# Two blocks of mixers on one core: the order of the opening steps, of the delta-rule helpers and of one gain load

### What does this kernel compute?

```python
x = first_block(...)      # 2 x hybrid_layer, then rms_norm with final_norm_g
x = second_block(x, ...)  # 2 x (swiglu, hybrid_mixer, swiglu), then rmsnorm

# hybrid_layer: proj = rms_norm(x, g) @ w_in; attention, convolution, retention;
#   x + (sum_i sigmoid(gate_i) * (branch_i @ w_branch_i)) @ w_out
# hybrid_mixer: the same frame, with two attentions (mla, fox) and a gated delta rule:
def chunk_gated_delta_rule(q, k, v, g, beta):        # chunks of 64 tokens, 8 heads
    k_beta = k * beta[..., None]
    m = jnp.where(strict, einsum(k_beta, k) * decay_mat, 0.0)
    t_inv = triangular_solve(eye + m, eye)
    w = t_inv @ (k_beta * jnp.exp(gc)[..., None])    # "weighted keys"
    u = t_inv @ v_beta
    qk = einsum(q, k) * decay_mat
    k_dec = k * jnp.exp(gc[..., -1:] - gc)[..., None]
    state0 = zeros                                   # scan over the chunks
    v_new = u_c - w_c @ state
    o_c = q_c @ state + qk_c @ v_new
    state = state * gl + einsum(k_c, v_new)
```

### What was edited?

It does six things. The memset of the delta state moves from the first state step to the earlier `small_values2`. In VectorE's list the fourth N (the scaling of the second 128 rows) moves behind two convolution steps and one D (QK of the first unit). In GpSimd's list each K moves from before its unit to behind it. The load of the final gain goes ahead of the next layer's first piece instead of its third. The opening list is reordered, and sixteen 128x128 matmuls on the identity, whose result is not used, are put into it (`warm_up`). In the first block, the rule that picks the ring slot of each piece breaks ties in another way.

```diff
--- before.py
+++ after.py
@@ -260,11 +260,11 @@
         "FAAWDAAAADFWADFWDFWDFDWDDDFWDDFWDAFDWADAFWADAAFWDADADDDAFAAAFDDAAAFDADAADAAADAAADADAXX"
     ),
     "DVE": (
-        "WMWMCWCCWCCMCCWMWCCCNQNDNNCCDWDWDWFDAAFWDAWDAWDAWDAWDAADDDWADWDADWADWDWDXWDXDDXWXXXDXWADADWDAWDA"
+        "WMWMCWCCWCCMCCWMWCCCNQNDNCCDNWDWDWFDAAFWDAWDAWDAWDAWDAADDDWADWDADWADWDWDXWDXDDXWXXXDXWADADWDAWDA"
         "WDDADDADAADFDAFDDAFXFXFXFXXFXF"
     ),
     "POOL": (
-        "MNNUUKDDDDDKDDDDDKDDXDDDKDDDDDFFXFF"
+        "MNNUUDDDDDKDDDDDKDDXDDDKDDDDDKFFXFF"
     ),
 }
 
@@ -392,7 +392,9 @@
 
             ways = [placed(pieces, n, shift, since) for shift in range(n) for since in range(n, len(pieces))
                     if first[pieces[since]] not in mixer]
-            return min((w for w in ways if w), key=lambda w: w[:2])[2]
+
+            ways = ways if blk else ways[::-1]
+            return min((w for w in ways if w), key=lambda w: (w[0], w[1] if blk else round(w[1], 1)))[2]
 
         self.slot = places(self.pieces, RING)
         self.high = places(self.split, HIGHS)
@@ -453,9 +455,9 @@
 
 
 FIRST = [("sq", 0, 0), ("sq", 0, 1), ("xt", 0, 0, 0), ("xt", 0, 0, 1), ("rs", 0, 0), ("sq", 0, 2), ("xt", 0, 1, 0),
-         ("sq", 0, 3), ("rs", 0, 1), ("xt", 0, 1, 1), ("rn", 0, 0), ("sh", ("in", 0)), ("xm", 0, 0, 0), ("xm", 0, 0, 1),
-         ("nl", 0, 0, 0), ("nl", 0, 0, 1), ("rn", 0, 1), ("sl", ("in", 0)), ("dh", 0), ("sh", ("in", 1)),
-         ("xm", 0, 1, 0), ("xm", 0, 1, 1), ("sl", ("in", 1)), ("nl", 0, 1, 0), ("nl", 0, 1, 1), ("dh", 1)]
+         ("sq", 0, 3), ("rs", 0, 1), ("xt", 0, 1, 1), ("rn", 0, 0), ("xm", 0, 0, 0), ("xm", 0, 0, 1),
+         ("nl", 0, 0, 0), ("nl", 0, 0, 1), ("rn", 0, 1), ("warm",), ("sh", ("in", 0)), ("xm", 0, 1, 0), ("xm", 0, 1, 1),
+         ("sl", ("in", 0)), ("dh", 0), ("sh", ("in", 1)), ("nl", 0, 1, 0), ("nl", 0, 1, 1), ("sl", ("in", 1)), ("dh", 1)]
 SETUP_AFTER = {("d", 1): 0, ("d", 3): 1, ("d", 4): 2, ("d", 5): 3, ("d", 6): 4}
 
 
@@ -1061,7 +1063,7 @@
             def head(L, before):
 
                 for n, piece in enumerate(PLANS[L[0]].pieces[:RING]):
-                    if n == 2 and L == (1, 0):
+                    if n == 0 and L == (1, 0):
                         load_gain(before)
                     if n == 2 and before is None:
                         load_tables()
@@ -1182,6 +1184,12 @@
                 w = weights_split(L, first, KD, 256)[0]
                 for _ in range((7, 11)[i]):
                     pe.matmul(bank_of(L, first)[:, 0:256], w[:, 0, 0:P], w[:, 1], start=True, stop=True)
+
+
+            def warm_up(L):
+                acc = bank_of(L, ("d", 0))
+                for _ in range(16):
+                    pe.matmul(acc[:, 0:P], ident, ident, start=True, stop=True)
 
 
             def h_ready(L, m, t):
@@ -1726,6 +1734,7 @@
                     mm.then_inc(setup_pe.sem, 1)
 
             parts["set"] = parameters_turned
+            parts["warm"] = warm_up
             pe.wait_ge(setup_const.sem, 16)
             pe.wait_ge(setup_gain.sem, 16)
             pe.transpose(bank[3][:, 0:8], par_rows[0:8, 0, :], ident[0:8, 0:8]).then_inc(setup_pe.sem, 1)
@@ -2352,6 +2361,7 @@
                 stt(z_abs[:, :, :], z[:, :, :], -1.0, z[:, :, :], ALU.mult, ALU.max).then_inc(z_done.sem, 1)
 
             def small_values2(L):
+                dve.memset(d_S, 0.0).then_inc(state_zero.sem, 1)
                 dve.wait_ge(*zlog_done(L, 1))
                 stt(log_f[:, :, :], z[:, :, 0:8], 0.0, z_log[:, :, 0:8], ALU.min, ALU.subtract)
                 link(stt(dgate[:, :, :], z[:, :, 8:16], 0.0, z_log[:, :, 8:16], ALU.max, ALU.add))
@@ -2485,7 +2495,6 @@
             def d_x1(L, t, c):
                 step = ("X1", t, c)
                 if (t, c) == (0, 0):
-                    dve.memset(d_S, 0.0).then_inc(state_zero.sem, 1)
                     dve.wait_ge(*state_zero(L, 1))
                 rows = slice(64 * c, 64 * c + 64)
                 for par_ in range(2):
```

### What does the profiler show before the change?

One profiled execution on the slowest core, in us unless ns is written; L12 is line 12 of the kernel. 1 busy time (PEld: TensorE's weight loads), 2 busy tenths in 40 slices (PEclk: granted clock), 3 DMA queues, 4 the chain that ended last, 5 costly groups with the idle time before them and its releaser, 6 DMA issues.

```text
span 2062.3 us, 36493 instructions
## 1 busy us (share of the span) xinstructions
PE 2004.9 (97%) x15589; PEld 1812.7 (88%) x15589; DVE 1326.4 (64%) x1734; ACT 906.9 (44%) x1282; POOL 191.1 (9%) x218
## 2 busy tenths in 40 slices
PE   6999999999989999899999999999999999999998
PEld 6999989999978889799988888888897999888887
DVE  4675684674877778754536877777777545357775
ACT  4544444444444446553423444444455543324443
POOL 0200013000100001400101000000014011110000
PEclk9999999999999999999999999999999999999999
DMA  6455455455556655333324666566553333235663
GB/s 221 144 167 177 165 168 172 156 163 164 174 157 191 184 184 169 103 115 112 103 83 138 186 187 186 169 195 186 186 177 113 104 123 101 85 123 164 190 197 133
DMA packets 347737, 320.41 MB, mean 155 GB/s; under 512 B 9932, under 2 KB 317753, under 8 KB 347577
## 3 DMA queue, kind: packets, MB, share of 16 engines
q1 hardware_dynamic: 345800, 317.60, 48.7%
q10 hardware_dynamic: 1776, 0.48, 0.1%
HBM read 317.01 MB, written 1.05 MB: 154 GB/s over the span
## 4 chain that ended last, share of the span: by engine, by line
PE 93%; DVE 2%; ACT 2%; issue 1%; DMA 1%; POOL 1%; SPq 0%; DVEq 0%; POOLq 0%; ACTq 0%
PE banks L1132 18%; PE banks L1133 17%; PE banks L1134 17%; PE banks L1196 16%; PE banks L1195 7%; PE banks L1127 6%; PE banks L1605 3%; PE banks L1153 3%; ACT ring_high L1743 1%; DVE ring_low L2061 1%; PE banks L1198 1%; PE banks L1336 1%; PE banks L1323 1%; DMA ring<-in_w_in 1%; PE banks L1332 0%
## 5 line engine op out<-in xcount | busy, mean ns | idle before, releaser
L2061 DVE TENSOR_TENSOR ring_low<-ring,ring_high 128x2048 fp32r<-128x2048 f32 x284 | 659.1, 2322 | 356.0 <-ACT ring_high L1743 354.3
L1743 ACT ACTIVATE ring_high<-ring 128x2048 fp32r<-128x2048 f32 x284 | 542.3, 1911 | 223.5 <-PE banks L1134 176.7
L1196 PE MATMUL banks<-hT_low,ring_high 128*128 128x512 f32 x1376 | 475.0, 396 | 0.0
L1132 PE MATMUL banks<-hT_low,ring_high 128*128 128x256 f32 x1408 | 409.2, 291 | 0.0
L1134 PE MATMUL banks<-hT_low,ring_low 128*128 128x256 f32 x1408 | 398.1, 283 | 0.0
L1133 PE MATMUL banks<-hT_low,ring_high 128*128 128x256 f32 x1344 | 380.5, 283 | 0.0
L1195 PE MATMUL banks<-hT_low,ring_low 128*128 128x256 f32 x1204 | 335.8, 279 | 0.0
L1196 PEld LDWEIGHTS banks<-hT_low,ring_high 128*128 128x128 f32 x1376 | 248.3, 188 | 47.9
L1132 PEld LDWEIGHTS banks<-hT_low,ring_high 128*128 128x128 f32 x1408 | 270.0, 192 | 5.2 <-issue 2.6
L1134 PEld LDWEIGHTS banks<-hT_low,ring_low 128*128 128x128 f32 x1408 | 269.8, 192 | 0.0
L1133 PEld LDWEIGHTS banks<-hT_low,ring_high 128*128 128x128 f32 x1344 | 258.1, 192 | 0.6 <-issue 0.5
(11 more groups left out here) (211 smaller groups left out, 2587.2 us busy)
## 6 DMA issues: line engine op xcount, KB each, us to landing
ring<-in_w_in SPq DMA_DIRECT2D x122, 1024.0 KB, 5.0
ring<-in_ffn_w_gu SPq DMA_DIRECT2D x176, 512.0 KB, 4.7
ring<-in_ffn_w_down SPq DMA_DIRECT2D x44, 1024.0 KB, 5.0
ring<-in_w_out SPq DMA_DIRECT2D x16, 1024.0 KB, 4.9
ring<-in_w_branch SPq DMA_DIRECT2D x12, 1024.0 KB, 5.0
ring<-in_w_br_mla SPq DMA_DIRECT2D x4, 1024.0 KB, 5.1
ring<-in_w_br_fox SPq DMA_DIRECT2D x4, 1024.0 KB, 5.1
ring<-in_w_br_dn SPq DMA_DIRECT2D x4, 1024.0 KB, 5.1
```

Of the source, the lines that this page charges most:

```text
L1132: pe.matmul(acc, lhs[0], rhs[0], start=start, stop=False)
L1196: mm = pe.matmul(acc[:, :], lhs(k)[0], h_pair[:, :, k], start=(k == 0), stop=(k == KD - 1))
L1743: return act.activation(o, i, ACT.Copy)
L2061: return dve.tensor_tensor(o, i0, i1, op)
```

### How fast was the old version?

| | |
|---|---|
| median of 3 launches | 2065.68 us (2064.43 to 2068.47) |
| profiled execution | 2064.05 us, its span 2062.3 us |
| TensorE matmul busy | 2004.9 us (97%) |
| VectorE, ScalarE, GpSimd busy | 1326.4, 906.9, 191.1 us (64%, 44%, 9%) |
| chain that ended last | 93% TensorE, 2% VectorE, 2% ScalarE |
| granted TensorE clock, mean | 0.993 |
| weights moved | 320.41 MB, 155 GB/s mean |

### Faster or slower?

Run time went down by 1.2%.

The changed kernel takes 2041.09 us (2040.20 to 2042.51, four runs) against 2065.05 us for the kernel before beside it: 23.96 us less, ratio 0.9883 with an interval of 0.9868 to 0.9899. The forecast was 2055.2 us, at most 2061.5 and at least 2049.5. The direction was right and the size less than half of what came.

What follows compares the result with a forecast made beforehand. TensorE, busy 97% of the span, was taken to bound the kernel, so only its holes counted. Mixers, gain load and opening summed to 12.4 us; less 1.9 us, this gave 2055.2 us, range 2049.5 to 2061.5 us.

Steps and rivals of the forecast that it cites:

- the opening: Start of the kernel: first weights' low-part split can begin some 1.8 us earlier, saving about 2 us with the warm-up.
- the mixers: Second block's mixers: three TensorE holes, each once per layer, shrink or close, giving about 8 us.
- the gain load: Between the blocks: VectorE idles 2.48 us for the final gain; an earlier load saves about 2.4 us.
- allowance: Whole sum: 1.9 us taken off for waits that come back elsewhere and the first block's untested slot choice.
- untested slot choice: First block's changed tie-breaking: no saving of its own, only named among reasons to take off 1.9 us.
- K1's wait: Second block's mixers: K1 waits 4.5 us for VectorE to drain QK; about 1 us per layer left, saving 2.5 us.
- the memset's 2.9 us: Second block's mixers: first state product waits 2.9 us for the memset; clearing the state earlier saves all of it.
- the keys: Second block's mixers: GpSimd's weighted keys, moved behind the unit, no longer hold the inverse's first level; saves 2.7 us.
- The rival: Eight units: weighted keys, now last, delay their product, adding 20 us, about 2075 us; slower by over 0.2% has 0.04.

### Why the prediction fell short

**The main cause.** The change took 23.96 us off in four separate parts: 10.7 us in the second block's mixers, 8.1 us by the tie rule in the first block, 3.9 us between the blocks and 2.3 us in the opening, each measured by a kernel with that part alone. All four take holes out of TensorE's work, and behind the holes stretches at half clock. The forecast was 10.5 us. Of the 13.5 us that it missed, 8.1 are the tie rule, for which it had no term, 2.7 the mixers, 1.5 the gain load and 0.3 the opening; the rest is an allowance that was larger than what the four parts lost together.

**The tie rule was left out of the sum: this step failed.** The prediction called it an untested slot choice and counted it only among the reasons to take 1.9 us off. It is worth 8.07 us alone, and the changed kernel with this one part taken back took 2049.17 us, 8.08 us more. It chooses no ring slot here. It changes which of three buffers takes the rounded high part of a weight piece, and so when the piece may be split into its high and low part: before, VectorE idled (4.93 us in the first layer, 10.95 us in the second) ahead of one split and later had two splits in a row, 4.49 us, ahead of the softmax steps that TensorE waited 2.25 us for, in both layers of the first block. With the rule one split moved into the idle time and the wait was 0.3 us. Behind the wait 1.7 us of half clock went too, in each layer.

**A hole was priced at its length.** Every term was read from the list of waits. In the kernel before, four of the holes that went were each followed by a stretch in which the granted clock was 0.50, which is the 1.2 GHz level, before it rose to 1.00 (2.4 GHz) again: one in each layer of the first block, the one for the gain, and the memset's in the second mixer. Summed over 2 us windows, the clock lost 1.7 us behind each, about 7 us of the gain. The Trainium skill, "TensorE: Matmul & The Clock Gate", section "Terms", counts the penalty as the time spent throttled times one less the granted share, which is the sum used here. The traces agree with it in the first block: 2.0 us of wait and 1.7 us of clock make 3.7 us, against 4.1 us by which the second layer came out shorter. They do not in the first unit of the mixers. There the clock lost 1.7 us in the first mixer and 3.4 us in the second, and the unit took as long (14.55 and 15.11 us) as in kernels where the stretch came later or was half as long, since GpSimd's list ended it.

**The gain load: mechanism right, size off.** The final gain, loaded earlier, was to save the 2.4 us that VectorE idled for it; with this edit alone the kernel took 3.87 us less. The rest is the 1.7 us of clock.

**The mixers: total near, terms wrong.** Predicted were about 8 us: 2.5 us from a shorter wait of the product K1 for VectorE, 2.9 us from the earlier memset of the delta state, and 2.7 us from the weighted keys, moved behind each unit in GpSimd's list. These edits alone measured 10.72 us, with an interval of 7.4 to 13.6 us. K1's wait went from 4.5 to 1.6 us, as forecast to be about 2 us, and the memset's 2.9 us went whole, with 1.7 us of clock behind them. But K1's wait and the keys stood in one line: with the keys left in place the first unit of the delta rule, from QK's product to the first level of the triangular inverse, got only 1.1 us shorter in the two mixers together, as that level then waited for the keys; moving the keys too gave 3.7 us more. Together that is 4.8 us, where the two terms had 5.2. A wait of 1.7 us per layer for a weight split, which now stands behind the scaling of the second rows and which the sum did not have, is inside these 4.8 us.

**The opening: total right.** Predicted were 2 us with the first weights' split begun 1.8 us earlier; the opening alone measured 2.27 us. In its trace the first product starts 1.05 us earlier, and the rest of the gain is that the first products ran at full clock (0.28 us each, 0.41 us before).

**The rival did not come.** The weighted keys behind the unit could have held the product that needs them, for 20 us. The list of TensorE's waits after has no row for that product.

**The allowance.** 1.9 us were taken off for waits that come back elsewhere and for the tie rule. Waits did come back, 1.7 us in each mixer, but the four parts alone add up to 24.9 us against 23.96 us together, and that 1 us is within the noise of the sum. The tie rule was a gain.

### What carries over to other kernels?

Before a rule in the program that makes the schedule is set aside as untested, build the step lists with and without it and see which steps move; here four moved splits were a third of the gain. Price a hole of TensorE by its length and by the granted clock in the windows behind it, and as a chance: here 11 of the first block's 12 holes of 2.25 us had such a stretch behind them, and 4 of the memset's 8 holes of 1.5 us. But do not count a stretch that lies in a span which another engine's list ends. Where two waits stand in one line, as K1's and the keys' here, measure the distance between two products at its ends in several traces; the waits in between trade places with the clock.

### What did the runs show of the hardware?

The opening with its sixteen matmuls on the identity changed the clock of the first dense products. In all five traces without it they were slow from the first one on, for 2.9 to 6.1 us (0.41 us each in the kernel before, from 21.8 to 24.5 us). In all three with it they began at 0.28 us each, 2.8 to 3.4 us behind the last of the sixteen. In two of these the pace stayed; in the changed kernel it fell to 0.41 us at 21.8 us, 1.3 us after work had begun again, and came back at 25.2 us. What the matmuls do by themselves, without the new order, was not tried.

The granted clock of a window can be wrong at the start of a record. From 22 to 24 us the kernel before got 10 matmuls into 2 us with a granted clock of 1.00, and the kernel with the tie rule alone got the same 10 with 0.50; in later windows at 1.00 there are 19 of the same kind. The Trainium skill, "TensorE: Matmul & The Clock Gate", section "Seeing it yourself", warns that such records have been seen to be unreliable. This case bears it out in the opening; where the clock was counted above, the number of matmuls in the window fell with it (11 at 0.50 beside 19 at 1.00).
